# Splitting the value products of latent attention into high and low parts, by ScalarE and GpSimd

## What was changed

For heads 1 to 15 and tiles j = 2 to 6, the value product becomes three `fp32r` products: high values by high weights, low values (64 columns) by high weights, high values by low weights. ScalarE copies `Pf` into `P_high` behind the exponential, and GpSimd subtracts it from `Pf` into `P_low`. Both parts have two buffers, and the copy waits for the value product of two such tiles earlier; `Pf` goes from four buffers to three and `QLO` from three to two. The values are copied in two pieces for each head (`VF` for j = 0 and 1, `VHI` for the rest), and VectorE makes their low parts (`VLO`), for which the next `query` of TensorE waits. `values` runs one score tile later than before. GpSimd splits its four weight blocks in quarters, ahead of each head's first subtraction, and divides and gates a pair between subtractions.

```diff
-    VV = [[reg(f"V{i}{e}", [P, 6, P], kb + 3 * e) for e in range(2)] for i, kb in enumerate((127, 100))]
+    V_KB = (127, 99)
+    V_first = reg("V_first", [P, 6, P], 127)
+    VF = [[reg(f"VF{i}{e}", [P, 2, P], kb + 3 * e) for e in range(2)] for i, kb in enumerate(V_KB)]
+    VHI = [[reg(f"VHI{i}{e}", [P, 4, P], kb + 3 * e + 1, F32R) for e in range(2)] for i, kb in enumerate(V_KB)]
+    VLO = [[reg("VLO00", [P, 4, 64], 78, F32R), at("VLO01", [P, 4, 64], F32R, tmp_at + 4 * KB)],
+           [at("VLO10", [P, 4, 64], F32R, squares_at + 4 * P * 4), at("VLO11", [P, 4, 64], F32R, tmp_at + 5 * KB)]]
     qf = [reg("qf0", [P, TA], 133), reg("qf1", [P, TA], 46)]
-    Pf = reg("Pf", [P, 4, T], 106)
+    Pf = reg("Pf", [P, 3, T], 105)
+    P_low = [reg(f"P_low{m}", [P, T], kb, F32R) for m, kb in enumerate((111, 113))]
+    P_HI_KB = ((97, 76), (115, 117))
+    P_high = [[reg(f"P_high{i}{m}", [P, T], kb, F32R) for m, kb in enumerate(kbs)] for i, kbs in enumerate(P_HI_KB)]
+    FIRST_LOW, LOWS = 2, 5
...
+    def in_parts(h, j):
+
+        return h > 0 and j >= FIRST_LOW
+
+    def low_index(h, j):
+
+        return LOWS * (h - 1) + j - FIRST_LOW
+
+    def read_by(m):
+
+        return N_S * (m // LOWS + 1) + FIRST_LOW + m % LOWS + 1
+
+    def high_home(h, j):
+        return P_high[1 if h >= A_HEADS - 2 else 0][low_index(h, j) % 2]
+
+    def whole_values(h):
+        return VF[h // 2 % 2][h % 2] if h else V_first
...
+        def split_part(n, i):
+
+            half, m = half_of(n), n - (N_IN - 1)
+            if i == 0:
+                pool.wait_ge(raw_full[half], 16 * (n // 2 + 1))
+                pool.wait_ge(block_done, n - 1)
+            pool.tensor_tensor(w_hi[:, half, part(i), :], raw_tiles(half)[:, part(i), :], one, ALU.mult).then_inc(hi_done, 1)
+            pool.wait_ge(hi_done, PARTS * m + i + 1)
+            low_of(half, half, i).then_inc(quarter_split if i < PARTS - 1 else split_full, 1)
+
+        def weigh_low(h, j):
+            m, i = low_index(h, j), N_S * h + j
+            pool.wait_ge(*p_high.at(m + 1))
+            pool.tensor_tensor(P_low[m % 2][:, :], Pf[:, i % 3, :], high_home(h, j)[:, :], ALU.subtract).then_inc(p_low.sem, 1)
+
+        n = before + 4
+        parts_of = {h: [(before + (h - 4) // PARTS, (h - 4) % PARTS)] for h in range(4, 12)}
+        parts_of[12] = [(before + 2, 0), (before + 2, 1)]
+        parts_of[13] = [(before + 2, 2)]
+        parts_of[14] = [(before + 2, 3), (before + 3, 0)]
+        parts_of[15] = [(before + 3, 1)]
+        for h in range(1, A_HEADS):
+            if h == 2:
+                pool.wait_ge(value_done, N_S)
+                pool.memset(VF[0][0][:, :, 64:128], 1.0)
+                pool.memset(VHI[0][0][:, :, 64:128].bitcast(F32), 1.0)
+            for block_n, i in parts_of.get(h, ()):
+                split_part(block_n, i)
+            for j in range(FIRST_LOW, N_S):
+                weigh_low(h, j)
+                if h >= 3 and h % 2 and j == FIRST_LOW:
+                    divide((h - 3) // 2)
+                if h >= 3 and h % 2 and j == FIRST_LOW + 1:
+                    gate_out((h - 3) // 2)
+        for i in range(2, PARTS):
+            split_part(before + 3, i)
+        divide(N_PAIRS - 1)
+        gate_out(N_PAIRS - 1)
...
+                    pe.wait_ge(*value_low.at(max(p, 1)))
...
-            v = VV[p % 2][e]
-            if j < 6:
-                mm = pe.matmul(pairs[1][:, 0, :], v[:, j, :], Pf[:, i % 4, :], start=(j == 0), stop=(j == 5), skip_group_check=True)
+            v, high_v, pairs_of = whole_values(h), VHI[p % 2][e], ((j, slice(0, T)),) if j < 6 else ((4, slice(0, C)), (5, slice(C, 2 * C)))
+            out, n = (pairs[1][:, 0, :], T) if j < 6 else (pairs[1][:, 1, 0:C], C)
+            begins, ends = (j == 0, j == 5) if j < 6 else (True, True)
+            if not in_parts(h, j):
+                pe.wait_ge(exp_done, i + 1)
+                for c, (tile, cols) in enumerate(pairs_of):
+                    mm = pe.matmul(out, v[:, tile, :], Pf[:, i % 3, cols], start=begins and c == 0, stop=ends and c == len(pairs_of) - 1,
+                                   skip_group_check=True)
             else:
-                for c in range(2):
-                    mm = pe.matmul(pairs[1][:, 1, 0:C], v[:, 4 + c, :], Pf[:, i % 4, C * c:C * c + C], start=(c == 0), stop=(c == 1),
+                high = high_home(h, j)
+                pe.wait_ge(*p_high.at(low_index(h, j) + 1))
+                if j == FIRST_LOW:
+                    pe.wait_ge(*value_low.at(p + 1))
+                for c, (tile, cols) in enumerate(pairs_of):
+                    pe.matmul(out, high_v[:, tile - FIRST_LOW, :], high[:, cols], start=begins and c == 0, stop=False, skip_group_check=True)
+                    pe.matmul(out[0:64, :], VLO[p % 2][e][:, tile - FIRST_LOW, :], high[:, cols], start=False, stop=False, skip_group_check=True)
+                pe.wait_ge(*p_low.at(low_index(h, j) + 1))
+                for c, (tile, cols) in enumerate(pairs_of):
+                    mm = pe.matmul(out, high_v[:, tile - FIRST_LOW, :], P_low[low_index(h, j) % 2][:, cols], start=False, stop=ends and c == len(pairs_of) - 1,
                                    skip_group_check=True)
             mm.then_inc(value_done, 1)
...
-                values(h, j)
+                if j:
+                    values(h, j - 1)
+                elif h:
+                    values(h - 1, N_S - 1)
+        values(A_HEADS - 1, N_S - 1)
...
-                ins = act.activation(VV[p % 2][e][:, :, c], wide(2).rearrange("p (a b) -> p a b", a=6)[:, :, c], ACT.Copy)
+                c, whole = slice(64 * e, 64 * e + 64), FIRST_LOW if p or e else 6
+                ins = act.activation(whole_values(2 * p + e)[:, 0:whole, 0:64], value_tiles(p)[:, 0:whole, c], ACT.Copy)
+                if whole < 6:
+                    ins = act.activation(VHI[p % 2][e][:, :, 0:64], value_tiles(p)[:, whole:6, c], ACT.Copy)
...
-            if i >= 4:
-                act.wait_ge(value_done, i - 3)
-            act.activation(Pf[:, i % 4, :], banks[i % 2][:, :], ACT.Exp, scale=A_SCALE).then_inc(exp_done, 1)
+            if i >= 3:
+                act.wait_ge(value_done, i - 2)
+            act.activation(Pf[:, i % 3, :], banks[i % 2][:, :], ACT.Exp, scale=A_SCALE).then_inc(exp_done, 1)
+            if in_parts(h, j):
+                m = low_index(h, j)
+                act.wait_ge(exp_done, i + 1)
+                if m >= 2:
+                    act.wait_ge(value_done, read_by(m - 2))
+                act.activation(high_home(h, j)[:, :], Pf[:, i % 3, :], ACT.Copy).then_inc(p_high.sem, 1)
...
-            dve.tensor_tensor(QLO[h % 3][:, :], qf[h % 2][:, :], QHI[h % 3][:, :], ALU.subtract).then_inc(query_low, 1)
+            if h >= 2:
+                dve.wait_ge(score_full, N_S * (h - 1))
+            dve.tensor_tensor(QLO[h % 2][:, :], qf[h % 2][:, :], QHI[h % 3][:, :], ALU.subtract).then_inc(query_low, 1)
+
+        def value_lo(p):
+            dve.wait_ge(value_copied, p + 1)
+            if p >= 2:
+                dve.wait_ge(value_done, N_S * (2 * p - 2))
+            for e in range(0 if p else 1, 2):
+                c = slice(64 * e, 64 * e + 64)
+                ins = dve.tensor_tensor(VLO[p % 2][e][:, :, :], value_tiles(p)[:, 2:6, c], VHI[p % 2][e][:, :, 0:64], ALU.subtract)
+            ins.then_inc(value_low.sem, 1)
...
+                    value_lo(after // 2)
```

More of the change, by code:

```diff
@@ L405, in build @@
     QHI = [reg(f"QHI{i}", [P, TA], kb, F32R) for i, kb in enumerate((136, 67, 73))]
-    QLO = [reg(f"QLO{i}", [P, TA], kb, F32R) for i, kb in enumerate((139, 70, 76))]
+    QLO = [reg(f"QLO{i}", [P, TA], kb, F32R) for i, kb in enumerate((139, 70))]
     KHI = [[reg(f"KHI{i}{e}", [P, TA], kb + 3 * e, F32R) for e in range(2)] for i, kb in enumerate((115, 79))]
     KLO = [[reg(f"KLO{i}{e}", [P, TA], kb + 3 * e, F32R) for e in range(2)] for i, kb in enumerate((121, 85))]
-    VV = [[reg(f"V{i}{e}", [P, 6, P], kb + 3 * e) for e in range(2)] for i, kb in enumerate((127, 100))]
-    qf = [reg("qf0", [P, TA], 133), reg("qf1", [P, TA], 46)]
-    Pf = reg("Pf", [P, 4, T], 106)
+    V_KB = (127, 99)
[4 more added lines that the diff above has]
+           [at("VLO10", [P, 4, 64], F32R, squares_at + 4 * P * 4), at("VLO11", [P, 4, 64], F32R, tmp_at + 5 * KB)]]
+    qf = [reg("qf0", [P, TA], 133), reg("qf1", [P, TA], 46)]
+    Pf = reg("Pf", [P, 3, T], 105)
[3 more added lines that the diff above has]
+    FIRST_LOW, LOWS = 2, 5
     Of = [reg("Of0", [P, TA], 91), reg("Of1", [P, TA], 40)]
@@ L417, in build @@
     OT_HI = [reg(f"OT_HI{k}", [P, TA], kb, F32R) for k, kb in enumerate((49, 52, 55, 58, 61, 64, 67, 100))]
-    OT_LO = [reg(f"OT_LO{k}", [P, TA], kb, F32R) for k, kb in enumerate((70, 73, 76, 79, 85, 97, 91, 103))]
+    OT_LO = [reg(f"OT_LO{k}", [P, TA], kb, F32R) for k, kb in enumerate((97, 73, 76, 79, 85, 70, 91, 103))]
     rope = at("rope", [P, 2, T], F32, tmp_at)
@@ L440, in build @@
     qproj_full = sem("qproj_full")
```

(51 more changed lines are left out.)

## The program it belongs to

```python
def mla_mixer(h, h_c, rows, need_ctx, w_in, g_qa, w_qb, g_kva, w_kvb):
    ...
    q, k, v, gate = project(h, True)
    q_c, k_c, v_c, gate_c = project(h_c, False)
    o, o_c = prefix_attention(q, k, v, q_c, k_c, v_c, (A_NOPE + A_ROPE) ** -0.5, need_ctx)
    return gated(o, gate), (gated(o_c, gate_c) if need_ctx else None)

def dense_attention(q, k, v, scale):
    ...
        s = jnp.einsum('bqhgd,bkhd->bhgqk', qb, k).astype(jnp.float32) * scale
        p = jax.nn.softmax(s, axis=-1).astype(v.dtype)
        return jnp.einsum('bhgqk,bkhv->bqhgv', p, v)
```

## The kernel as it stood

| quantity | value |
|---|---|
| time, median of 3 runs | 1636.33 us (1633.72 to 1636.77) |
| the profiled execution's own time | 1638.55 us |
| its span | 1636.7 us |
| busy share of the span: TensorE, VectorE, ScalarE, GpSimd | 96%, 61%, 42%, 56% |
| first and last value product of the latent heads | 853.1 us, 1109.2 us |
| busy in 1030 to 1050 us (20 us): TensorE, VectorE, ScalarE, GpSimd | 19.90, 13.46, 12.16, 4.66 us |
| granted clock there | 1.00 |

### Its profile

One profiled execution on the slowest core, in us unless ns is written; L12 is line 12 of the kernel. 1 busy time (PEld: TensorE's weight loads), 2 busy tenths in 40 slices (PEclk: granted clock), 3 DMA queues, 4 the chain that ended last, 5 costly groups with the idle time before them and its releaser, 6 DMA issues.

```text
span 1636.7 us, 27199 instructions
## 1 busy us (share of the span) xinstructions
PE 1570.9 (96%) x11052; PEld 1271.6 (78%) x11052; DVE 994.4 (61%) x1296; ACT 693.1 (42%) x1199; POOL 923.3 (56%) x735
## 2 busy tenths in 40 slices
PE   8999888999999999989999999999989999999997
PEld 7677887678888888877877777768878888888775
DVE  6699885747556640044445766664686665666665
ACT  5552775333222220032246555563263344444562
POOL 5344887838999999966471313326634443344521
PEclk9999999999999999999999999999999999999998
DMA  6121104422222334231210000004231101111301
GB/s 203 73 103 52 55 4 158 155 104 78 103 90 90 103 123 160 103 141 54 75 52 27 27 0 27 0 1 155 78 139 54 43 36 52 52 52 52 119 36 52
DMA packets 19452, 126.07 MB, mean 77 GB/s; under 512 B 2160, under 2 KB 2416, under 8 KB 5264
## 3 DMA queue, kind: packets, MB, share of 16 engines
q1 hardware_dynamic: 19200, 124.02, 21.1%
q10 hardware_dynamic: 144, 0.52, 0.1%
HBM read 122.43 MB, written 2.10 MB: 76 GB/s over the span
## 4 chain that ended last, share of the span: by engine, by line
PE 79%; DVE 10%; issue 6%; ACT 3%; POOL 2%; DMA 0%; SPq 0%; ACTq 0%; POOLq 0%; DVEq 0%
PE banks L861 7%; PE banks L862 6%; PE banks L863 6%; PE banks L1403 5%; PE banks L1583 4%; PE banks L1586 4%; PE banks L1584 4%; PE banks L1382 4%; PE banks L1265 3%; PE banks L1270 3%; PE banks L1266 3%; PE banks L1238 2%; PE banks L1236 2%; PE banks L1237 2%; PE banks L1638 2%
## 5 line engine op out<-in xcount | busy, mean ns | idle before, releaser
L720 POOL TENSOR_TENSOR w_hi<-raw,der 128x512 fp32r<-128x512 f32 x296 | 334.2, 1139 | 400.3 <-PE banks L1586 203.4
L707 POOL TENSOR_TENSOR w_lo<-raw,w_hi 128x512 fp32r<-128x512 f32 x336 | 477.0, 1432 | 58.8 <-ACT w_hi L1739 58.5
L861 PE MATMUL banks<-h_hi,w_hi 128*128 128x512 f32 x464 | 184.2, 397 | 0.3 <-DVEq L2437 0.3
L862 PE MATMUL banks<-h_lo,w_hi 128*128 128x512 f32 x464 | 180.7, 389 | 0.0
L863 PE MATMUL banks<-h_hi,w_lo 128*128 128x512 f32 x464 | 180.6, 389 | 0.0
L1583 PE MATMUL banks<-h_hi,w_hi 128*128 128x512 f32 (+1 forms) x384 | 145.7, 379 | 1.3 <-DVE h_lo L3018 1.3
L1584 PE MATMUL banks<-h_lo,w_hi 128*128 128x512 f32 (+1 forms) x384 | 130.6, 355 | 0.0
L2264 ACT ACTIVATE dP<-banks,der 128x768 f32<-128x768 f32 x60 | 54.1, 902 | 159.7 <-DVE der L3116 159.7
L1586 PE MATMUL banks<-h_hi,w_lo 128*128 128x512 f32 (+1 forms) x384 | 115.9, 356 | 0.0
L776 POOL TENSOR_TENSOR Of<-Of,Ls 128x768 f32<-128x768 f32 x8 | 14.7, 1832 | 172.9 <-DVE Ls L2913 172.9
L861 PEld LDWEIGHTS banks<-h_hi,w_hi 128*128 128x128 f32 x464 | 87.1, 188 | 25.7 <-issue 7.5
(11 more groups left out here) (541 smaller groups left out, 3834.0 us busy)
## 6 DMA issues: line engine op xcount, KB each, us to landing
raw<-in_stream SPq DMA_DIRECT2D x83, 1024.0 KB, 4.8
ada_home<-in_ada_w SPq DMA_DIRECT2D x18, 1024.0 KB, 7.1
xT<-in_x_t SPq DMA_DIRECT2D x4, 512.0 KB, 8.3
raw<-in_ada_w SPq DMA_DIRECT2D x2, 1024.0 KB, 4.8
xT<-in_x_t SPq DMA_DIRECT2D x1, 2048.0 KB, 7.4
ada_late_home<-in_ada_w SPq DMA_DIRECT2D x2, 1024.0 KB, 5.8
ada_end<-in_ada_w SPq DMA_DIRECT2D x2, 1024.0 KB, 9.9
out_t<-z SPq DMA_DIRECT2D x8, 256.0 KB, 2.1
```

Source lines behind the costliest of these rows:

```text
L707: return pool.tensor_tensor(lo[:, h, part(i), :], raw_tiles(half)[:, part(i), :], hi[:, h, part(i), :], ALU.subtract)
L720: pool.tensor_tensor(hi[:, h, part(i), :], raw_tiles(half)[:, part(i), :], one, ALU.mult).then_inc(hi_done, 1)
L861: pe.matmul(banks[b][:, :], hi, tile(rhs_hi, k), start=(at_k == 0), stop=False)
L862: pe.matmul(banks[b][:, :], hi, tile(rhs_lo, k), start=False, stop=False)
```

## Measured

New time over old: 1.0123, so slower.

The changed kernel takes 1657.97 us (median of 4 runs, 1654.42 to 1663.37) against 1636.55 us before (1633.72 to 1637.61). The ratio is 1.0123, with a 95% interval from 1.0102 to 1.0144: slower by 17 to 24 us.

The account below looks back on a forecast made before the run. TensorE, busy 19.90 of 20 us, was taken to bound the latent heads. Waits of 18 us (12, 5, and 1 to 2) against 11 us saved made 7 us slower, less about 3: 1640 us, range 1628 to 1652.

Parts of the forecast that it names:

- TensorE's saving of 11 us: Latent heads: three products take 0.72 or 0.70 us instead of 0.85, saving about 0.15 us on each of 75 tiles.
- The chain at the end of even heads, 2 us each: Two 0.6 us copies join row copy, key copies and KLO before TensorE's query: 2 us stall in six heads, 12 us.
- The value copies of odd heads, 0.7 us: In odd heads the value copies and the new VLO add about 0.7 us in seven heads, 5 us.
- one score of delay covers exponential, copy and subtraction: Delaying value products one score tile gives about 4 us, enough for the 2.7 us of exponential, copy and subtraction.
- fits on average: GpSimd's five subtractions at 1.49 us, 7.4 us a head, fit on average beside its divisions and quarters.
- Two quarters in heads 12 and 14 and the last subtraction add 1 to 2 us: GpSimd's two weight quarters in heads 12 and 14 and its last subtraction add 1 to 2 us of waits.
- The deduction of 3 us, because copies may start before their predecessors end: About 3 us taken off the 7 us slowdown, as copies may start before their predecessors end.

## Looking back

### Why the prediction had the direction right and the size wrong

The change made the kernel 21 us slower (1636.55 to 1657.97 us) because the copies and subtractions that feed the cheaper products, and the delay that was to hide them, made TensorE lose about 4.3 us more in each pair of heads, where the products save 1.6. TensorE had no slack in this stage, and a pair went from 33.46 to 36.14 us. With the copies and the subtractions both taken out the kernel took 1635.81 us, with the value products also back at their old place 1626.3 us. So the copies and subtractions cost about 22 us together, the delay about 10, and the shorter products give back about 11. Between the first exponential and the last value product of one profiled execution of each kernel, where the rest of the program has no part, the same three steps are 25, 6 and 9 us. The forecast was 1640 us, 4 slower, and its range ended at 1652.

- **TensorE's saving of 11 us: right.** The forecast took 0.15 us off each of 75 value products. They take 0.70 us where the f32 product took 0.86. Without the copies, the subtractions and the delay the kernel was 11.6 us faster than before, 8.6 of it in the heads, though some waits for KLO were left. The Trainium skill says in "FP8 and Floating Point Precision", section "TensorE Precision Notes", that true FP32 makes four passes through the array; the trace is near that, with 0.86 us for one f32 product against 0.23 us for one `fp32r` product, 3.7 times as much.
- **The chain at the end of even heads, 2 us each: right in place and size, and the copies are half of it.** The forecast said that ScalarE's two copies would push the row copy, the key copies and VectorE's KLO back. TensorE idled 0.55 us for the row copy and 1.16 us for KLO; by the starts of its matmuls it lost 0.8 and 1.4 us there, where it had lost 0.3 before, 1.9 us more together. Without the copies these waits were halved. Of those for KLO, 7.0 us in all heads, 2.2 stayed even with copies, subtractions and delay all out: TensorE, with less to do, gets there earlier, as the forecast also had it.
- **The value copies of odd heads, 0.7 us: too much.** TensorE lost about 0.3 us there (1031.72 to 1032.12, where two rows are 0.12 apart without a wait).
- **"one score of delay covers exponential, copy and subtraction", 2.7 us in about 4: this step failed.** The low parts were in time until the last head, but the forecast took the delay itself for free. With the delay alone, in the kernel before, a pair took 34.69 us and the kernel 1646.78 instead of 1636.7 us. The last value product of a head comes a step later, so the copy of the sums comes later. VectorE's 1.75 us reciprocal waits for it ahead of the next maximum, and TensorE's next tops product waits for that maximum, 0.92 us in each pair. With those two instructions exchanged the delay cost nothing (1636.55 us, against 1637.86 for the kernel before on that chip). The slack was there to be read: before the change that maximum ended only 0.30 us ahead of the product that needed it.
- **GpSimd "fits on average": true, and the wrong question.** It was busy 132.69 of 220 us. But its gate product moved onto VectorE's sum of two operands in SBUF, which took 2.25 us in odd heads where it had taken 1.11, so that TensorE's row product waited 0.74 us, 4.5 us in all. The forecast had no term for this, though the 1.11 us stood in the trace of before beside 0.68 in the even heads. With the subtractions left out, this wait and those of the last head (next point) were gone and the kernel was 10 us faster.
- **"Two quarters in heads 12 and 14 and the last subtraction add 1 to 2 us": mis-sized.** The place was another and the size 5.5 us: in head 15 the division and gating, 2.5 us each, stood between subtractions. TensorE waited 2.79 and 2.44 us for them. Its granted clock fell too: after the 2.79 us of idling and 1.1 us of work it went from 1.00 to half, 1.2 GHz, and its mean from 1129 to 1136 us was 0.51. TensorE was busy 4.55 of these 7 us, so at full clock it would have needed about 2 us less, an estimate. Whether the other runs paid this isn't known. Their mean clocks (0.987, 0.992 and 0.991, and 0.988 here) don't tell, as the clock falls elsewhere too, here between 200 and 300 us.
- **The deduction of 3 us, because copies may start before their predecessors end: unfounded.** ScalarE's instructions do overlap by about 0.1 us, but the 1.9 us lost at the end of an even head has that in it already.

Put right, the forecast's sum comes near, as an estimate from these waits: its 4 us, and 7 for the delay, 4.5 for the row product, 4 more for the last head and 2 for its clock, without the deduction of 3, and with 3 less for the value copies, make 21.5 us.

What stays open is how the 22 us split between copies and subtractions inside one head: each alone gave 10 to 11 us back, and a pair shortened by 1.58 us without the copies and by 0.94 without the subtractions. Leaving out one also moves the other in time, and only the wait of the row product and those of the last head were traced to GpSimd one by one. The low part of the query, too, took 1.68 us in the median beside the subtractions and 0.96 without them.

### What to carry to other kernels

When TensorE is already busy without a gap, a cheaper product pays only if nothing that feeds it stands in a chain that TensorE waits for; so for each engine that gets new work, look for the instruction of it that ends just before TensorE needs it (here 0.3 us for a maximum, and nothing for KLO, for which TensorE already lost 0.26 us before the change), not at its busy share. Moving a step later moves all that reads its result: follow the result through the in-order engines, since there one late operand holds up everything queued behind, and exchanging two instructions can give the whole loss back. Work of GpSimd on SBUF is to be placed where VectorE isn't adding two SBUF operands on the path.

### What the runs showed of the hardware

VectorE's additions and subtractions with both inputs in SBUF stretched beside GpSimd: the rotation sum from 0.68 to 2.25 us beside a gate product, and the low part of the query from 0.96 to 1.68 us and 2.09 us beside a subtraction. GpSimd stretched as well where VectorE was first: its division and gating in head 15 took 2.5 instead of 1.8 us, with VectorE's OT_LO under way when each began. Those with one input in PSUM did not: KLO took 1.92 us for two, as before, while GpSimd wrote a weight quarter, and the maxima kept 0.9 to 0.96 us. The Trainium skill says this in "SBUF — State Buffer", section "Who interferes with whom": a VectorE instruction with two SBUF inputs contends with a GpSimd instruction that reads SBUF, the lock on the shared ports is exclusive, and the order of issue decides who blocks. The trace agrees: GpSimd began at 1023.45 us, 0.12 ahead of the sum, and the sum ended at 1025.82, 0.53 us behind GpSimd's end. In the kernel before, where the gate product was nearly through when the sum began, the sum ended 0.54 us behind it, and without the subtractions again 0.54.

The weight load of 64 columns took 136 ns in the mean against 189 ns for 128 columns, and brought nothing: the product with low values takes its 0.23 us like the others.
